# Experts' rows gathered from the residual, and a fourth 2 MB place for early expert weights

### Which function is being tuned?

```python
DEPTH = 2                      # layer 0: mLSTM mixer, layer 1: sparse attention (NSA)
SEQ, D_MODEL = 256, 1024
MOE_EXPERTS, MOE_TOPK, MOE_HIDDEN = 32, 2, 256

def rmsnorm(x, g):
    xf = x.astype(jnp.float32)
    y = xf * lax.rsqrt(jnp.mean(xf * xf, axis=-1, keepdims=True) + RMS_EPS)
    return (y * g.astype(jnp.float32)).astype(x.dtype)

def hier_moe(h, w_group, b_group, w_router, b_router, w_gate, w_up, w_down):
    ...                        # gate: [1, 256, 32], two experts of one group per token
    def per_seq(args):
        xs, gs = args
        a = jnp.einsum('sd,edf->sef', xs, w_gate)
        u = jnp.einsum('sd,edf->sef', xs, w_up)
        hid = jax.nn.silu(a) * u * gs[..., None].astype(xs.dtype)
        return jnp.einsum('sef,efd->sd', hid, w_down)
    return lax.map(per_seq, (h, gate))

def reference(...):
    h = x
    for layer in range(DEPTH):
        if layer < N_A_LAYERS:
            h = h + mlstm_mixer(rmsnorm(h, mlstm_norm[i]), ...)
        else:
            shared = nsa_shared_kv(h, kv_norm, kv_w, ...)
            h = h + nsa_mixer(rmsnorm(h, nsa_norm[j]), ..., *shared)
        h = h + hier_moe(rmsnorm(h, moe_norm[layer]), ...)
    return rmsnorm(h, final_norm)
```

### What was edited?

The experts' gather reads `h` itself, and the token's `rstd` goes into the selection matrix: `Sel` holds `rstd` where it held 1. Each selection is made by four comparisons with a multiplication, and one addition. `xs` is no longer written in an expert layer and serves as a place for weights, and a stretch of 1 MB is added to `area`; in exchange, constants that only the first mixer needs are kept in that stretch instead of a place of their own. So four tiles (all downs of group 0, all ups of group 1) lie outside the ring, and ring loads are one fewer per layer. All these loads are issued on the sync engine's queue. In layer 0, 5 MB of them wait only for the transposes of the mixer's heads ahead of its output projection (`hsT_done`), the others for the end of that projection or for the router's matmuls. In layer 1, 1 MB waits for nothing in the layer, 1 MB for the end of attention, the rest for the output projection and the router's matmuls. The final norm's gain is loaded into `xs` once the downs of group 0 of layer 1 are used, where it was loaded after the last addition to `h`.

```diff
-L_MOE = (8, 61)
-N_SPARE = 3
-L_KV0, L_CMP, L_KV1, L_Q, L_NOUT = 53, 54, 55, 57, 59
-N_LOADS = 106
+L_MOE = (8, 60)
+N_SPARE = 4
+L_KV0, L_CMP, L_KV1, L_Q, L_NOUT = 52, 53, 54, 56, 58
+N_LOADS = 104
...
-AREA = 16384
+AREA = 18432
...
-            return const[:, place[name][0]:place[name][1]]
+            at, to = place[name]
+            return const[:, at:to] if to <= kept else area[:, AREA - 2048 + at - kept:AREA - 2048 + to - kept]
...
-        spare_half = cut(8192, 10240)
+        spare_half = [cut(8192, 10240), cut(16384, 18432)]
...
+        Sel2 = cut(15616, 15872, ("p (t n) -> p t n", {"t": T}))
+        junk = cut(10240, 12288, ("p (t n) -> p t n", {"t": T}))
+
+        spare_down = [xs[:, :, :, :].rearrange("p t k q -> p (t k q)"), spare_half[1]]
+        spare_up = [xT[0][:, :, :].rearrange("p a b -> p (a b)"), spare_half[0]]
...
-        gfin = cut(0, 1024)
+        gfin = xs[:, 0, :, :].rearrange("p k q -> p (k q)")
...
-            return first and (j == 0 and m >= 4 or j == 1 and m == 2)
+            return first and (j == 0 and m >= 4 or j == 1 and m in (2, 3))
...
+                def downs(e, n):
+                    return moe_w_down[layer, e:e + n].rearrange("r (f p) d -> p r f d", p=P)
+
+                def ups(e, n):
+                    return moe_w_up[layer, e:e + n].rearrange("r (p k) f -> p r (k f)", k=KT)
+
+                def spare_all():
+
+                    sp.dma_start(pair_down_of(spare[0]), downs(0, 2)).then_inc(spare_in, 16)
+                    sp.dma_start(spare[1].rearrange("p (r c) -> p r c", r=2), ups(GROUP, 2)).then_inc(spare_up_in, 16)
+
+                def spare_start():
+
+                    sp.wait_ge(*((spare_used, 4) if layer else (hsT_done, 4)))
+                    sp.dma_start(spare_down[1].rearrange("p (r f d) -> p r f d", r=1, f=FT), downs(3, 1)).then_inc(spare_in, 16)
+                    if layer:
+                        sp.wait_ge(oN_done, T * NH // 2)
+                        sp.dma_start(spare_up[1].rearrange("p (r c) -> p r c", r=1), ups(GROUP + 3, 1)).then_inc(spare_up_in, 16)
+                    else:
+                        spare_all()
+
+                def spare_rest():
+
+                    if layer:
+                        spare_all()
+                    sp.dma_start(spare_down[0].rearrange("p (r f d) -> p r f d", r=1, f=FT), downs(2, 1)).then_inc(spare_in, 16)
+                    if not layer:
+                        sp.dma_start(spare_up[1].rearrange("p (r c) -> p r c", r=1), ups(GROUP + 3, 1)).then_inc(spare_up_in, 16)
+                    sp.wait_ge(route_done, layer + 1)
+                    sp.dma_start(spare_up[0].rearrange("p (r c) -> p r c", r=1), ups(GROUP + 2, 1)).then_inc(spare_up_in, 16)
...
+                            if first and (j, m) == (1, 0):
+                                spare_start()
+                            if first and (j, m) == (1, 2):
+                                spare_rest()
...
-            sp.wait_ge(h_ready, 16)
+            sp.wait_ge(spare_used, 8)
...
-                squares(2 * layer + 1)
-
-                act.dma_start(pair_down_of(spare[0]), moe_w_down[layer, 0:2].rearrange("r (f p) d -> p r f d", p=P)).then_inc(spare_in, 16)
-                act.dma_start(spare_down[1], moe_w_down[layer, 3].rearrange("(f p) d -> p f d", p=P)).then_inc(spare_in, 16)
-                act.dma_start(spare[1].rearrange("p (r c) -> p r c", r=2), moe_w_up[layer, GROUP:GROUP + 2].rearrange("r (p k) f -> p r (k f)", k=KT)).then_inc(spare_up_in, 16)
-                act.wait_ge(route_done, layer + 1)
-                act.dma_start(spare_down[0], moe_w_down[layer, 2].rearrange("(f p) d -> p f d", p=P)).then_inc(spare_down_in, 16)
+                squares(2 * layer + 1, junk)
...
-                scale_rows(2 * layer + 1)
-
+
+                dve.wait_ge(rstd_ready, 2 * layer + 2)
...
-                def select_first(row, b, t, n):
-                    return dve.tensor_scalar(Sel[:, b, t, 0:n], row, vals[:, 0, t:t + 1], None, ALU.is_equal)
-
-                def select_second(row, b, t, n):
-                    return dve.scalar_tensor_tensor(Sel[:, b, t, 0:n], row, vals[:, 1, t:t + 1], Sel[:, b, t, 0:n], ALU.is_equal, ALU.add)
+                def select(row, b, n, inc, count):
+
+                    for t in range(T):
+                        for m, dst in ((0, Sel[:, b, t, 0:n]), (1, Sel2[:, t, 0:n])):
+                            inc(dve.tensor_scalar(dst, row, vals[:, m, t:t + 1], rstd[:, t:t + 1], ALU.is_equal, ALU.mult))
+                    count()
+                    return dve.tensor_tensor(Sel[:, b, :, 0:n], Sel[:, b, :, 0:n], Sel2[:, :, 0:n], ALU.add)
...
-                            for t in range(T):
-                                inc(select_first(row, (j + 1) % 2, t, P))
-                            for t in range(T):
-                                select_second(row, (j + 1) % 2, t, P).then_inc(sel_ready, 1)
+                            select(row, (j + 1) % 2, P, inc, count).then_inc(sel_ready, 1)
...
-                    pe.wait_ge(sel_ready, T * (p0 + j + 1) + T * TURN * i)
+                    pe.wait_ge(sel_ready, p0 + j + 1 + TURN * i)
                     for k in range(KT):
                         for t in range(T):
-                            ins = mm(bank[5 + k // 4][:, k % 4 * P:(k % 4 + 1) * P], xs[:, t, k, :], Sel[:, j % 2, t, :],
+                            ins = mm(bank[5 + k // 4][:, k % 4 * P:(k % 4 + 1) * P], h_kp[:, t, k, :], Sel[:, j % 2, t, :],
...
-                                    pe.wait_ge(spare_up_in, 16 * (layer + 1))
-                                    w += [v.rearrange("p (k f) -> p k f", k=KT) for v in (spare[1][:, 0:LOAD // 2], spare[1][:, LOAD // 2:LOAD])]
+                                    pe.wait_ge(spare_up_in, 48 * (layer + 1))
+                                    places = (spare[1][:, 0:LOAD // 2], spare[1][:, LOAD // 2:LOAD]) if half == 0 else spare_up
+                                    w += [v.rearrange("p (k f) -> p k f", k=KT) for v in places]
...
-                            pe.wait_ge(spare_in, 32 * (layer + 1))
-                            pe.wait_ge(spare_down_in, 16 * (layer + 1))
+                            pe.wait_ge(spare_in, 48 * (layer + 1))
```

More of the change, by code:

```diff
@@ L110, in constants @@
     parts = {
-        "ident": np.eye(P), "mask_q": np.where(col > row, NEG, 0), "mask_k": np.where(col < row, NEG, 0),
-        "before": row < col, "ones": np.ones((P, P)), "iota": np.tile(np.arange(NE), (P, 1)),
+        "ident": np.eye(P), "ones": np.ones((P, P)), "iota": np.tile(np.arange(NE), (P, 1)),
         "cos": tok(c), "sin": tok(s), "ccos": pad(cc), "csin": pad(cs),
         "cmask": tok(np.where(ok, 0, NEG)), "cvalid": tok(ok.any(1)[:, None]),
-        "sel": sel.reshape(P, -1), "slot_key": KEY * (GROUP * np.arange(QUADS)[None, :] + row // WIN) + row % WIN, "lane": row % WIN,
+        "slot_key": KEY * (GROUP * np.arange(QUADS)[None, :] + row // WIN) + row % WIN, "lane": row % WIN,
         "slot_row": np.tile(np.arange(NE * WIN) // WIN * KEY + np.arange(NE * WIN) % WIN, (P, 1)),
         "key_e": np.tile(KEY * np.arange(NE), (P, 1)),
-        "ones_s": np.ones((P, S)), "desc": np.tile(np.arange(ME, 0, -1), (P, 1)),
+        "desc": np.tile(np.arange(ME, 0, -1), (P, 1)),
+        "sel": sel.reshape(P, -1), "ones_s": np.ones((P, S)),
+        "mask_q": np.where(col > row, NEG, 0), "mask_k": np.where(col < row, NEG, 0), "before": row < col,
     }
@@ L159, in build @@
         area = sb("area", [P, AREA])
-        const = sb("const", [P, n_const])
+        kept = place["sel"][0]
+        const = sb("const", [P, kept])
         h = sb("h", [P, T, D])
@@ L208, in build @@
         tmpA = cut(9728, 11776, ("p (t h v) -> p t h v", {"t": T, "h": MH}))
+        first_c = cut(16384, 16384 + n_const - kept)
+        sel = c("sel").rearrange("p (h m) -> p h m", h=MH)
         gpre = sb("gpre", [P, T, NGATE])
@@ L254, in build @@
         Sel = cut(15104, 15616, ("p (b t n) -> p b t n", {"b": 2, "t": T}))
-        spare_down = [xT[0][:, :, :].rearrange("p a b -> p (a b)"), spare_half]
+        Sel2 = cut(15616, 15872, ("p (t n) -> p t n", {"t": T}))
+        junk = cut(10240, 12288, ("p (t n) -> p t n", {"t": T}))
+        spare_down = [xs[:, :, :, :].rearrange("p t k q -> p (t k q)"), spare_half[1]]
+        spare_up = [xT[0][:, :, :].rearrange("p a b -> p (a b)"), spare_half[0]]
         xwin = xT[1][:, :, :].rearrange("p k t -> p (k t)").rearrange("p (b k n) -> p b k n", b=2, k=KT)
@@ L284, in build @@
         half_done = sem("half_done")
-        spare_in, spare_up_in, spare_down_in, spare_used = map(sem, ("spare_in", "spare_up_in", "spare_down_in", "spare_used"))
+        spare_in, spare_up_in, spare_used, spare_up_used = map(sem, ("spare_in", "spare_up_in", "spare_used", "spare_up_used"))
         hi_ready, parts_ready, mid_used, xh_ready, xl_ready = map(sem, (
@@ L371, in moe_load @@
             if first:
-                return L_MOE[layer] + 4 + m - (m > 2)
```

(48 more changed lines are left out.)

### What does the profiler show before the change?

The page is one execution under the profiler, slowest core; times in us unless marked ns, Lnnn a source line. Parts: engine busy times, 40 slices in busy tenths (PEclk is TensorE's granted clock), DMA queues, the critical chain, the costliest instruction groups (busy, mean ns, idle before and its releaser), DMA issues.

```text
span 816.6 us, 12480 instructions
## 1 busy us (share of the span) xinstructions
PE 640.5 (78%) x5189; PEld 449.1 (55%) x5189; DVE 294.4 (36%) x685; ACT 191.0 (23%) x433; POOL 12.9 (2%) x15
## 2 busy tenths in 40 slices
PE   3999969599757856866899899989598866865863
PEld 3988757465433433433688777767565442442431
DVE  3556164732201201104646458774632201201102
ACT  3344333121001101102433317772111100100101
POOL 0000000000000000000000300000000000000000
PEclk9999969699989889888899969999699988889888
DMA  9967502979999999999943500003979999999991
GB/s 330 387 194 272 203 0 104 365 305 422 414 415 421 416 415 422 415 412 307 367 169 142 205 1 2 1 1 108 404 307 420 418 413 420 417 417 418 417 370 79
DMA packets 63203, 239.18 MB, mean 293 GB/s; under 512 B 14128, under 2 KB 14256, under 8 KB 46640
## 3 DMA queue, kind: packets, MB, share of 16 engines
q1 hardware_dynamic: 60464, 225.87, 70.6%
q10 hardware_dynamic: 2688, 12.58, 3.8%
HBM read 237.40 MB, written 1.05 MB: 292 GB/s over the span
## 4 chain that ended last, share of the span: by engine, by line
PE 53%; DMA 34%; DVE 9%; issue 1%; ACT 1%; SPq 1%; POOL 0%; DVEq 0%; ACTq 0%; POOLq 0%
DMA ring<-in_moe_w_up 28%; PE bank L1322 18%; PE bank L1473 11%; DMA ring<-in_moe_w_down 6%; PE bank L1337 3%; PE bank L1434 3%; PE bank L1515 3%; PE bank L1650 3%; PE bank L1446 2%; PE bank L1677 1%; PE bank L1657 1%; PE bank L1294 1%; PE bank L1694 1%; PE bank L1592 1%; DVE ring_r L406 1%
## 5 line engine op out<-in xcount | busy, mean ns | idle before, releaser
L1473 PE MATMUL bank<-ring,xT 128*32 128x256 f32 x1984 | 147.6, 456 | 98.5 <-DMA ring<-in_moe_w_up 65.0
L1473 PEld LDWEIGHTS bank<-ring,xT 128*32 128x32 f32 x1984 | 82.9, 130 | 164.5 <-issue 120.8
L1000 DVE TENSOR_TENSOR area<-bank,area 128x256 f32<-128x256 f32 x16 | 6.8, 424 | 249.5 <-ACT area L639 249.5
L1322 PE MATMUL bank<-ring_r,xs_wide 128*128 128x512 f32 x176 | 70.4, 400 | 0.0
L1434 PE MATMUL bank<-area,xs 128*128 128x128 f32 x512 | 65.2, 289 | 5.9 <-DVE area L951 5.9
L1434 PEld LDWEIGHTS bank<-area,xs 128*128 128x128 f32 x512 | 62.5, 203 | 12.0 <-DVE area L951 6.1
L1446 PE MATMUL bank<-area 128*128 128x512 f32 x128 | 60.3, 596 | 1.6 <-issue 1.6
L639 ACT ACTIVATE area<-bank 128x256 f32<-128x256 f32 x16 | 6.1, 383 | 235.6 <-PE bank L1473 235.6
L1515 PE MATMUL bank<-ring,area 128*32 128x512 f32 x448 | 51.0, 595 | 4.6 <-DMA ring<-in_moe_w_down 4.6
L406 DVE TENSOR_TENSOR ring_r<-ring,hi_A 128x1024 fp32r<-128x1024 f32 x32 | 38.6, 1222 | 27.0 <-ACT hi_A L400 27.0
L400 ACT ACTIVATE hi_A<-ring 128x1024 fp32r<-128x1024 f32 x32 | 33.0, 1053 | 34.4 <-PE bank L1322 20.0
(11 more groups left out here) (245 smaller groups left out, 898.6 us busy)
## 6 DMA issues: line engine op xcount, KB each, us to landing
ring<-in_moe_w_gate SPq DMA_DIRECT2D x32, 2048.0 KB, 19.7
ring<-in_moe_w_up SPq DMA_DIRECT2D x30, 2048.0 KB, 19.1
ring<-in_moe_w_down SPq DMA_DIRECT2D x28, 2048.0 KB, 18.6
ring<-in_mlstm_w_in SPq DMA_DIRECT2D x6, 2048.0 KB, 20.0
ring<-in_kv_w SPq DMA_DIRECT2D x3, 2048.0 KB, 15.0
ring<-in_mlstm_w_out SPq DMA_DIRECT2D x2, 2048.0 KB, 12.4
area<-in_moe_w_down ACTq DMA_DIRECT2D x2, 2048.0 KB, 11.4
area<-in_moe_w_up ACTq DMA_DIRECT2D x2, 2048.0 KB, 19.4
```

The lines of the kernel that those rows point to most:

```text
L1322: ins = mm(bank[b + t][:, :], xp[:, k, at], w[:, k, :], start=(k == 0 and m == 0), stop=(k == KT - 1 and m == 2))
L1473: ins = mm(bank[4][r * WIN:(r + 1) * WIN, m * F:(m + 1) * F], xwin[:, j % 2, k, r * WIN:(r + 1) * WIN], w[r][:, k, :], start=(k == 0), sto ...
```

### What were the times without the change?

| what | us |
|---|---|
| time, median of 3 runs | 823.36 |
| the runs | 823.21 to 827.68 |
| time of the profiled execution | 818.51 |
| its span | 816.6 |
| TensorE busy in it | 640.5 (78%) |
| VectorE busy | 294.4 (36%) |
| ScalarE busy | 191.0 (23%) |
| chain of waits, share of TensorE and of DMA | 53% and 34% |
| mean granted TensorE clock | 0.901 |

### Did it help?

Run time went up by 0.93%.

| kernel | runs | median us | range |
|---|---|---|---|
| before | 7 | 823.21 | 821.54 to 827.68 |
| after | 7 | 830.25 | 828.01 to 831.39 |

The ratio after to before is 1.0093, with a 95% interval of 1.0066 to 1.0119: the change makes the kernel 0.9% (7 us) slower, a small difference that is clear of the noise. The forecast was 812 us with a range of 806 to 819.

What follows compares the result with a forecast made beforehand. The prediction took the ring's weight stream, with DMA full at about 418 GB/s, to bound the two expert layers. Its terms, -10.0 - 2 + 2 - 1.5 = -11.5 us, gave 812 us, range 806 to 819.

Steps and rivals of the forecast that it cites:

- A strided load costs 57 ns more per record: In the expert layers' gathers, strided loads of h take 197 ns against 140 ns packed; 32 loads take 1.8 us more.
- Two slower gathers ahead of the ring's refill lose 1 us per layer: The ring's seventh refill may wait for the second group's down weights, delayed by slower gathers: +2 us in all.
- The fourth place takes one tile of 5.0 us out of each layer's stream, 10.0 us in all: In both expert layers, idle DMA time fills a fourth 2 MB place for nothing, shortening each weight stream: -10.0 us.
- The start of the stream moves by -1 us per layer: Before each expert layer's stream, 2.2 us of row scaling goes, against longer selection and slower first gather: -2 us in all.
- The final norm's gain leaves the end, -1.5 us: At the kernel's end, the gain's 3.7 us load leaves the path; squares and power, about 2.2 us, take over.

### Why was the prediction wrong?

The change was forecast to make the kernel 11 us faster; it made it 7 us slower. The main cause is the stationary operand of the gather. Reading every eighth number of the residual, 32 weight loads and their matmuls took 7.65 to 7.9 us where they took 3.7 to 3.8 us at full clock from a packed tile. Three such gathers, at 10.1 us more together, lie ahead of the moment at which the second group's down weights are used, and the ring's next loads wait for that moment. The strided gather from the residual put into the kernel before, with the weights' tiles loaded by DMA as before, gave 831.45 us, and with a packed slice in place of the strided one 820.48 us; the changed kernel with packed slices gave 812.86 us. (The kernel before took 821.01 us beside these. Packed slices of the residual hold other features, so they do the same work with other results and only tell the time.)

Step by step:

- **A strided load costs 57 ns more per record.** This term was mis-sized, and it is the step that decided the outcome: the mean record went from 203 to 335 ns, 132 ns more, and a gather at full clock from 3.7 to 7.65 us, 3.9 us more and not 1.8. It was read off transposes, another kind of instruction, between a strided source (197 ns) and a packed one (140 ns), and carried over. How fast the transposes follow each other doesn't show the step at all: at full clock 16 loads took 1.86 us strided and 1.73 us packed. The Trainium skill, "SBUF — State Buffer", in "Door 1: The DMA port swizzle", has the rule that bears on this: an access is at full rate while at least two hits fall into a 16-byte line. The trace agrees: with 3.65 us for 32 packed loads, a stride of two numbers, which still leaves two in 16 bytes, took 3.85 us, and one of four, which leaves one, 7.54 us. The same place in the Trainium skill gives four float32 numbers as how far one can stride for free; measured here as a stride, four already costs double.
- **Two slower gathers ahead of the ring's refill lose 1 us per layer.** The mechanism was right, and the refill named was the one that waited; its size was wrong. Even at the forecast's own price two gathers were 3.6 us, of which 1 us was counted, with no reason given for the rest. The end of the second group's downs came 10 us later (50.74 us after the start of the first gather, not 40.65), and DMA was half idle at 200 to 210 us. From there, by the order of the loads, 32 tiles were left to stream with three places as with four, and it took 164.9 to 165.5 us to the last down matmuls, in both layers and in both kernels with strided gathers. So the layer's end comes no earlier than the later of two bounds: the stream from its first refill, and 165 us after the second group's downs. The forecast counted the first and corrected it for the second, instead of working out both.
- **The fourth place takes one tile of 5.0 us out of each layer's stream, 10.0 us in all.** In the changed kernel nothing of it reached the end of either layer: with strided gathers and three places a layer took 215.7 to 216.2 us from first gather to last down matmuls, with four 215.7 to 215.8. With packed gathers and three places the kernel took 820.48 us, with packed gathers and four 812.86 us; less 1.6 us at the end, that is 6.0 us for both layers by medians (about 1 to 11 us by the intervals), and 3.5 us by the stages of the two traces. The second bound takes part of the tile: in layer 0 of the trace with four places the second group's downs ended at 204.96 us, plus 165 us leaves the last down matmuls at 370.0 us at the earliest, where they began at 371.62. That bound would still have let 4.0 us be won in each layer, and 2.3 and 1.2 us were; what took the rest stays open.
- **The start of the stream moves by -1 us per layer.** It moved the other way, by +2.0 us in layer 0. The scaling was no time to be saved: from the additions to the residual to the first gather it took 16.03 us and takes 15.91 us, as the 2.2 us of scaling had hidden the router's matmuls, which VectorE now waits for until 151.70 us, and the selection grew by 0.5 us. Then the first gather is 2.15 us longer.
- **The final norm's gain leaves the end, -1.5 us.** That held: -1.6 us.

With a gain of 4.8 us per layer behind the second group's downs (169.83 to 165.04) and a loss of 10.1 us ahead of it, each layer is 5.3 us longer. The profiled execution of the changed kernel also comes 1.1 us later to the first expert layer. That shift arises before 111 us, where no early load has started, and the granted clock is 0.83 at 90 to 100 us (1.00 before). The traces with packed slices and four places show the same and more (0.71 and 0.70, and a first gather at 163.4 and 163.2 us); the two further ones with three places have 1.00 there and a first gather at 159.5 and 159.7 us. So in these six executions it goes with the rest of the change and not with the gather's stride; what in it takes the clock away was not tested.

### What carries over to other kernels?

- Before a copy is dropped because a matmul could read the source at a stride, look at the packing of the stationary operand: in float32 a stride of two numbers cost 5% and one of four doubled the load. Price it by the same kind of instruction; transposes of the same data were a poor proxy (their loads took 1.86 us strided and 1.73 us packed, 16 each).
- In a stream with a ring, work out both bounds: bytes left from the first refill, and bytes left from the last use that the compute engine reaches before it falls behind the stream. A further place outside the ring shortens the first alone; with packed gathers it was worth 3.5 us in the traces, of the 10 us that two tiles take.
- Slack is local. The same slow gather delayed the second group's downs by its full time in the first three groups (10.1 us a layer) and cost hardly any in the five behind them (0.8 us in layer 0), where TensorE waits for DMA anyway.

### What did the runs show of the hardware?

- At full clock the weight loads of 128 float32 columns in the gathers took 3.65 us for 32 when packed, 3.85 us at a stride of two numbers, 7.54 us at four and 7.68 us at eight: one each 114, 120, 236 and 240 ns.
- The transposes showed no such step. 16 of them with the residual at a stride of eight numbers as their source took 2.05 to 2.07 us at full clock, about 129 ns each; their loads took 1.86 us, and 16 loads of transposes from a packed area 1.73 us. (Where the granted clock was 0.71 the 16 strided ones took 2.75 us.)
- In the kernel before, TensorE was busy for 1.5 us of the 10 us of routing ahead of the first gather, and the granted clock was 0.50 there (1.2 GHz). It rose to 1.00 (2.4 GHz) by the end of that gather, with a mean of 0.64 over it, and of 0.63 over the first gather of the changed kernel. The packed gather took 5.75 us there and not 3.73, the strided one 7.90 us and not 7.65: the strided load hides most of the lower clock.
